# Products of the states with C ahead of the diagonal products in a chunked scan

## What was changed

In groups 0 to 6, TensorE does the products with C ahead of the diagonal ones in the break behind slot 3; its waits go with them. On VectorE the first read of the states' banks (`from_states` 0) changes places with `within` 0: it now stands right behind slot 3's convolution, ahead of that slot's SiLU, and `within` 0 stands behind `from_states` 1. The last group keeps its order, and no line of ScalarE is touched.

```diff
@@ VectorE: scan_ops
                 if slot == 3 and not last_g:
-                    from_states(g, 0, tmp)
                     from_states(g, 1, c_tan)
+                    within(g, 0, half)
                     add_states(g, 0, tmp)
                     add_states(g, 1, c_tan)
                     from_states(g, 2, tmp)
@@ VectorE: ssd_iteration, between a slot's convolution and its SiLU
                     if scan and slot == 3 and slot in slots:
-                        within(m * 2 + half, 0, half)
+                        from_states(m * 2 + half, 0, tmp)
@@ TensorE: the diagonal products move into a function of their own
+            def within_chunks(g):
+                last_g = isinstance(g, int) and g == GROUPS - 1
+                pe.wait_ge(m_done, g * HPG + HPG)
+                if last_g:
+                    pe.wait_ge(prev_done, g + 1)
+                    pe.wait_ge(prev1_in, g + 1)
+                for j in range(2):
+                    for c in range(NC):
+                        for i in range(2):
+                            r = 2 * j + i
+                            ins = T.matmul(bank[6 + j][i * HD:(i + 1) * HD, c * P:(c + 1) * P],
+                                           x_nat[:, c, r * HD:(r + 1) * HD], rows[:, r, c * P:(c + 1) * P],
+                                           start=True, stop=True)
+                            if c == NC - 1:
+                                ins.then_inc(diag_done, 1)
@@ TensorE: scan_ops
-                if slot == 3:
-                    (the same lines)
+                if slot == 3 and last_g:
+                    within_chunks(g)
                 if slot == 3 or slot == 4 and last_g:
                     pe.wait_ge(prev_done, g + 1)
                     pe.wait_ge(prev1_in, g + 1)
                     for n in range(4) if not last_g else range(2) if slot == 3 else range(2, 4):
                         ...
                         ins.then_inc(off_done, 1)
+                if slot == 3 and not last_g:
+                    within_chunks(g)
```

## What the kernel has to compute

```python
def ssd_chunked(xin, a, bm, cm):
    ...
    y_diag = jnp.einsum('bclgn,bcsgn,bgrcls,bcsgrp->bclgrp', C, B, L, X)
    decay_states = jnp.exp(a_cs[..., -1:] - a_cs)
    states = jnp.einsum('bcsgn,bgrcs,bcsgrp->bcgrpn', B, decay_states, X)
    ...
    _, prev = lax.scan(step, init, (jnp.moveaxis(states, 1, 0), jnp.moveaxis(chunk_decay, -1, 0)))
    y_off = jnp.einsum('bclgn,bcgrpn,bgrcl->bclgrp', C, prev, jnp.exp(a_cs))
    return (y_diag + y_off).reshape(b, l, g, r, p).astype(xin.dtype)

# in ssd_mixer: both directions are added, with the inputs xs scaled by D
y = direction(0, False) + direction(1, True) \
    + xs * d_skip.reshape(SSD_GROUPS, SSD_HPG)[:, :, None]
y = rmsnorm(y * jax.nn.silu(z), norm_w)
```

## Where the time went without the edit

| | |
|---|---|
| Time, median of 3 runs | 764.84 us (764.78 to 765.16) |
| Time of the profiled execution | 764.98 us |
| Its span, from the first to the last instruction | 763.2 us |
| TensorE busy, products | 751.6 us (98%) |
| VectorE busy | 479.7 us (63%) |
| ScalarE busy | 412.4 us (54%) |
| GpSimd busy | 453.3 us (59%) |
| Chain that ended last, by engine | PE 88%, DVE 4%, issue 4%, ACT 2%, POOL 2% |
| Granted clock of TensorE | 1.000 |

### Profiler output for the unedited kernel

The page is one execution under the profiler, slowest core; times in us unless marked ns, Lnnn a source line. Parts: engine busy times, 40 slices in busy tenths (PEclk is TensorE's granted clock), DMA queues, the critical chain, the costliest instruction groups (busy, mean ns, idle before and its releaser), DMA issues.

```text
span 763.2 us, 11694 instructions
## 1 busy us (share of the span) xinstructions
PE 751.6 (98%) x3876; PEld 613.9 (80%) x3876; DVE 479.7 (63%) x889; ACT 412.4 (54%) x823; POOL 453.3 (59%) x263
## 2 busy tenths in 40 slices
PE   7999999999999999999999999999999999999998
PEld 6888888888888888888878888877777777777776
DVE  4777768575858677686951111465657566666756
ACT  7665664738284655749432245256556555555641
POOL 7474876758495767756854335764654646555261
PEclk9999999999999999999999999999999999999999
DMA  8367465544626264544623224313222131230002
GB/s 249 89 223 173 159 151 179 140 166 120 211 74 184 100 165 165 139 167 112 236 69 116 84 82 133 109 55 108 79 75 89 55 101 55 86 106 27 28 1 111
DMA packets 100197, 91.11 MB, mean 119 GB/s; under 512 B 5456, under 2 KB 87728, under 8 KB 97080
## 3 DMA queue, kind: packets, MB, share of 16 engines
q1 hardware_dynamic: 95936, 67.25, 29.8%
q10 hardware_dynamic: 4088, 23.24, 9.8%
q0 software_dynamic: 128, 0.05, 0.0%
HBM read 88.13 MB, written 2.39 MB: 119 GB/s over the span
## 4 chain that ended last, share of the span: by engine, by line
PE 88%; DVE 4%; issue 4%; ACT 2%; POOL 2%; DVEq 0%; ACTq 0%; POOLq 0%
PE bank L1606 72%; PE bank L1781 3%; PE bank L1753 2%; PE bank L1766 2%; PE bank L1918 2%; PE bank L1948 1%; PE bank L1725 1%; POOL stat L517 1%; PE bank L1738 1%; PE bank L1616 1%; PE bank L1940 1%; PE bank L1627 1%; DVE am L1395 1%; PE bank L1934 0%; PE bank L1834 0%
## 5 line engine op out<-in xcount | busy, mean ns | idle before, releaser
L526 POOL TENSOR_TENSOR w_lo<-w_raw,w_hi 128x1024 fp32r<-128x1024 f32 x104 | 256.2, 2467 | 217.4 <-ACT w_hi L693 211.8
L1606 PE MATMUL bank<-hn_hi,w_hi 128*128 128x512 f32 x376 | 150.2, 399 | 0.0
L1606 PE MATMUL bank<-hn_hi,w_lo 128*128 128x512 f32 x376 | 146.9, 391 | 0.0
L693 ACT CAST w_hi<-w_raw 128x1024 fp32r<-128x1024 f32 x104 | 108.9, 1049 | 70.1 <-PE bank L1606 65.8
L1606 PE MATMUL bank<-hn_lo,w_hi 128*128 128x512 f32 x376 | 146.4, 389 | 0.0
L1606 PE MATMUL bank<-w_hi,hn_hi 128*128 128x512 f32 x316 | 126.9, 402 | 0.5 <-DVE hn_lo L1266 0.5
L1606 PE MATMUL bank<-w_hi,hn_lo 128*128 128x512 f32 x316 | 123.6, 391 | 0.0
L1606 PE MATMUL bank<-w_lo,hn_hi 128*128 128x512 f32 x316 | 123.0, 389 | 0.0
L1148 DVE SCALAR_TENSOR_TENSOR c_acc<-bank,par,c_acc 128x510 f32<-128x510 f32 (+1 forms) x128 | 95.9, 749 | 27.3 <-ACT c_acc L743 18.5
L1606 PEld LDWEIGHTS bank<-hn_hi,w_lo 128*128 128x128 f32 x376 | 70.6, 188 | 15.2
L1606 PEld LDWEIGHTS bank<-hn_lo,w_hi 128*128 128x128 f32 x376 | 70.7, 188 | 14.1
(11 more groups left out here) (254 smaller groups left out, 1282.8 us busy)
## 6 DMA issues: line engine op xcount, KB each, us to landing
w_raw<-in_ssd_w_in SPq DMA_DIRECT2D x48, 512.0 KB, 4.3
w_raw<-in_attn_w_in SPq DMA_DIRECT2D x64, 256.0 KB, 3.1
rows<-acs_rows ACTq DMA_DIRECT2D x14, 1024.0 KB, 5.6
edec<-exp_rows ACTq DMA_DIRECT2D x16, 512.0 KB, 6.2
w_raw<-in_ssd_w_out SPq DMA_DIRECT2D x16, 512.0 KB, 3.6
w_raw<-in_attn_w_out SPq DMA_DIRECT2D x16, 256.0 KB, 3.1
wbias<-bias_rows SPq DMA_DIRECT2D x8, 448.0 KB, 4.2
rows<-in_x SPq DMA_DIRECT2D x4, 512.0 KB, 5.2
```

The costliest lines, as they stand in the source:

```text
L526: nc.gpsimd.tensor_tensor(w_lo[:, s, :], w_raw[:, s, :], f32(w_hi[:, s, :]), ALU.subtract)\
L693: nc.scalar.copy(w_hi[:, s, :], w_raw[:, s, :]).then_inc(hi_done, 1)
L1606: ins = T.matmul(dst, a[i], b[j], start=first and n == 0, stop=last and n == 2)
```

## A guess before measuring

The prediction took TensorE to bound the scan, busy for 98% of the span. Six stalls of 1.65 us plus 1.9 us in the first group summed to 11.8 us, giving 776.5 us, range 774.3 to 778.5.

## Measured

The edit cost 1.8% of the run time.

The changed kernel took 778.69 us in the median of four executions (777.58 to 780.21), the kernel before 764.81 us beside it: a ratio of 1.0184, with a 95% interval of 1.0172 to 1.0197. The four executions stand in two pairs: 777.58 and 777.85 us at a mean granted clock of 1.000, 779.54 and 780.21 us at 0.998. The profiled one is the 780.21 us, with a span of 778.5 us against 763.2.

A forecast was written before the change was run, and what follows sets the result against it.

The forecast's parts named there:

- the mechanism: Break behind slot 3: with products with C moved ahead of diagonal ones, TensorE waits for the states; 11.8 us in all.
- no engine could make the copy sooner: Steady group: ScalarE's copy follows the evacuation, which itself waits for the projection, so its result is there only at 240.42.
- the step that failed: First group: VectorE's state releases the products at 71.27, and 1.9 us of diagonal work comes behind the wait.
- The steady groups: Six groups: first product with C starts at about 240.55 in place of 238.90, so TensorE stands 1.65 us each time.
- VectorE gains nothing: VectorE reads the banks from 243.4 on, behind its convolution, so what it gains there is off the path.
- The way back: VectorE's earlier reads shorten later TensorE waits, out of 11.6 us idle over the span, repaying the stalls: 765 us.
- the chance of 0.95 on slower: Whole kernel: the forecast gave faster 0.02, same 0.03 and slower 0.95.

## Afterwards

### Why the mechanism was right and the time too low

**The main cause.** TensorE bounds this kernel, and the diagonal products were what it did while the states became ready. With the products of the states with C ahead of them, TensorE waits in six groups for ScalarE's copy of the second state, 9.2 us in all, and once, in the first group, for VectorE's third state, 2.2 us. The prediction said both, and named the reason: the copy stands on ScalarE behind the evacuation of a projection that ends just then. In a steady group of the trace after, the evacuation starts at 248.29, the copy at 248.97, and the products at 249.69, 1.98 us behind the start of the last projection product, where the diagonal products had followed at 0.32. With the copy put ahead of the evacuation the wait for it was gone, and the kernel took 768.89 us in place of 778.69, although the products kept their new order. The prediction held that no engine could make the copy sooner. That is so only while ScalarE keeps its order: with the copy first, it started 0.36 us ahead of the last projection product. The Trainium skill's page "TensorE: Matmul & The Clock Gate" (Architectural detail: the array is 16× 32×32, not 1× 128×128) says that ScalarE and VectorE take their instructions strictly in order. The trace agrees: the copy's input was there at 247.28, yet while the copy stood second it did not start before 248.97, though ScalarE was idle for 1.68 us ahead of the evacuation.

**The first group: the step that failed.** The prediction priced the first group at 1.9 us, the diagonal work that comes behind the wait, at TensorE's full clock. The profiled execution paid 3.7 us there (9.00 for 5.32). TensorE stood for 2.24 us, and behind that its granted clock was 0.50 (72.5 to 74.0 us), so that 24 products took 4.54 us in place of 2.92. No sign of this stands in the trace of the kernel before, in which TensorE stood there for 0.35 us only and the clock was 1.00. It comes in some executions: two of four of the changed kernel ran at a mean clock of 1.000 and took 777.6 and 777.9 us, two ran at 0.998 and took 779.5 and 780.2. The median lies between the pairs, just above the 778.5 us at which the range ended. How many of four executions lose the clock is chance: had all kept it, the time would have been about 777.7 us, inside the range. With TensorE's old order in the first group alone, the clock stayed at 0.999 to 1.000 and all four executions lay between 775.40 and 775.89 us. In three traces with the first group's stall (the whole change, the copy put ahead, TensorE's order alone) the clock fell to 0.50 right behind it. So the first group's stall is what brings the fall of the clock; the six stalls of 1.6 us did not. Whether its greater length or its place decides is not shown. The Trainium skill's page "TensorE: Matmul & The Clock Gate" (Part 1: The HAM clock gate) tells of a gate with two levels, 1.2 and 2.4 GHz, which falls to the lower when TensorE has been idle, and of a phase that differs from execution to execution. The rows show the level of 0.50 and the difference between executions.

The executions at the lower clock are 2.2 us longer in the mean (779.88 against 777.72), and the slower products explain 1.6 us (4.54 less 2.92). With TensorE's order alone the difference is 1.8 us. Where the rest lies stays open, since no execution of the whole change at the full clock was traced; in the traced one at the lower clock, 0.4 us lies behind the last product, and need not belong to the clock.

**The steady groups: the wait was right, the rest of the break was not.** The prediction took 1.65 us a group. The start of the first of the two kinds of products did move by 1.66 us (1.98 for 0.32), but the break grew by 1.80 us (6.72 for 4.92). The prediction counted the delay from the 0.32 us at which the diagonal products used to start. With the copy put ahead of the evacuation, in breaks in which nothing waited, the products with C started 0.23 us behind the last projection product, and the break was as long as before (4.90 us): the order itself has no price. Measured from there the wait costs 1.75 us (1.98 less 0.23), and the 24 products, coming out of it, take 2.84 us to the start of what follows in place of 2.77. The six groups together cost 10.5 us in place of 9.9. This and a first group of 2.05 us at the full clock (an estimate: 9.00 less 5.32, less 1.63 for the slower products, which took 4.47 us to the start of what follows in place of 2.84) make 12.6 us. With the 0.3 us of VectorE's order below they make 12.9, and the executions at the full clock were 12.8 and 13.0 us longer, where the prediction's sum was 11.8.

**VectorE gains nothing: right.** The earlier reads were said to be off the path. VectorE's new order alone, on the kernel before, gave 764.98 us against 764.66 (ratio 0.9994 to 1.0013), and TensorE's order alone 778.91 us, nearly the whole cost. VectorE's new order brings one small wait, of TensorE for 0.3 us near the end of the kernel; it stands in each of the four traces with that order and in neither of the two without it, and its cause is open. In the changed kernel VectorE reads the states' banks at 252.56, right behind its convolution, about 2 us after the first of them was ready: what held it was its own work.

**The way back: not there.** That TensorE's idle time later in the span would pay for the stalls was given 765 us. TensorE's busy time grew by 3.4 us, the span by 15.3, and no later wait shrank to pay for it. The kernel became 1.8% slower, clear of noise (ratio 1.0172 to 1.0197), as forecast in direction. By a threshold of 2%, the forecast of 776.5 us (1.5%) and the outcome would both count as the same, so the chance of 0.95 on slower holds for the direction alone.

### What to carry to other kernels

Ahead of a change of order on the bounding engine, ask what each piece of its work covers: here 1.9 us of diagonal products covered a copy that came no sooner because another engine did it behind work that the end of the projection releases. When a wait is new, look at the order of the engine that ends it; here the copy ahead of the evacuation took 9.8 us off, and where nothing else waited, the new order cost nothing. Price a stall of the matrix engine at both clock levels, and expect a time in two clusters when only some executions lose the clock.

### What the runs showed of the hardware beside this

One idle stretch of TensorE of 2.24 us, after a long busy one, was followed by a granted clock of 0.50 in some executions and not in others: in two of four of the changed kernel, two of four with the copy ahead, and three of four with TensorE's order alone, by their mean clocks. Six idle stretches of 1.6 us, each about 44 us apart, showed no such fall in any of the four executions that had these alone.
